# A two-block transformer layer kernel: the setup of the first block is reordered over the engines, and two loads move to the end of its first stage

### Which function is being tuned?

```python
def first_block(x, c, w_ada, b_ada, w_in, b_in, ...):
    # hybrid_layer: LN(x) * (1 + scale(c)) + shift(c); projection by w_in;
    # hyena branch and dilated attention branch; gates; w_out; residual with gate(c)
...
s = jnp.einsum('bdnqhe,bdnkhe->bdnhqk', qb, kw).astype(jnp.float32) * (E ** -0.5)
s = s - slopes[:, None, None] * dist[:, None]
s = jnp.where(valid[:, None], s, -jnp.inf)
lse = jax.nn.logsumexp(s, axis=-1)
...
```

### Which lines change?

In `front`: the load of the first weight tile is issued behind three loads of small rows; the loads of w_ada start after the second quarter of x instead of the third; the rests of weight tiles 0 and 1 move from VectorE to GpSimd, and ScalarE rounds both tiles before the columns 3 to 7 are taken. ScalarE normalises the second half of x (`deviations(1)`) ahead of the modulation rows and the second layer's sine instead of behind them, and VectorE computes its reciprocals inside its second network layer, after that layer's first operation. VectorE modulates both halves of x (before: ScalarE the second half), and ScalarE puts the first four decays between its roundings. At the end of `front` the weight loads 21 to 26 go ahead of the store of the hyena output and the loads of `dist`. The first scaling of `dist` moves from VectorE's end of `front` into `dilated_attention`, behind all four copies of value rows and ahead of the first score unit, which before came behind the first copy.

```diff
--- before.py
+++ after.py
@@ -251,7 +251,7 @@
     posT, hA, kk = (K.at(SLOT[5] + S * n, S) for n in range(3))
...
     late = K.at(SLOT[5] + 4 * CH, 2, 2, CH)
-    gate_row, gate_bias, cond = K.at(SLOT[5] + 7 * CH, 256), K.at(SLOT[5] + 6 * CH, 256), K.at(SLOT[5] + 6 * CH + 256, KT, 32)
+    gate_row, gate_bias, cond = K.at(SLOT[5] + 4 * CH, 256), K.at(SLOT[5] + 6 * CH, 256), K.at(SLOT[5] + 6 * CH + 256, KT, 32)
     o = HT_HI
...
     w4_first, bias_first = K.at(SLOT[5], CH), K.at(SLOT[5] + CH, CH)
@@ -314,7 +314,6 @@
         mod_done, mod_taken, col_done, modT_ready, hyc_ready = s("mod_done"), s("mod_taken"), s("col"), s("modT"), s("hyc")
...
         tr_done, xt_taken, hT_ready, h_hi, h_rest = s("tr"), s("xt"), s("hT"), s("h_hi"), s("h_rest")
-        h1_mod = s("h1_mod")
         f_mm, dec_ready, f_ready, hl_ready, hs_mm, hs_ready = s("f_mm"), s("dec"), s("f_ready"), s("hl"), s("hs_mm"), s("hs")
...
         w_hi, w_rest, proj_mm, p_ready, conv_done, t_done, row_ready = s("w_hi"), s("w_rest"), s("proj"), s("p"), s("conv"), s("t"), s("row")
@@ -347,10 +346,10 @@
                     sp.dma_start(wf[HD * d:HD * d + HD, n, HD * d:HD * d + HD], io[name][0]).then_inc(small_in, 16)
...
             load_x(3)
-            load_w(0)
             sp.dma_start(rows[0:72, 0, :], io["b_in"].rearrange("o (n p) -> (o n) p", p=P)).then_inc(row0_in, 16)
...
             sp.dma_start(rows[108:120, 0, :], io["conv_b"].rearrange("o (n p) -> (o n) p", p=P)).then_inc(row0_in, 16)
+            load_w(0)
             load_w(1)
...
             sp.dma_start(tcol, io["times"]).then_inc(decay_in, 16)
@@ -395,15 +394,13 @@
             for l in range(8):
...
                 load_matrix("inv", l)
-            for T in range(15, 21):
+            for T in range(15, T_ALL + 1):
                 load_w(T)
+            sp.wait_ge(gate_in, 16)
             sp.wait_ge(y_ready, 4)
...
                 sp.dma_start(K.at(BIAS, 2, 1536)[:, h, :], io["dist"]).then_inc(K.dist_in, 16)
-            for T in range(21, T_ALL + 1):
-                load_w(T)
-            sp.wait_ge(gate_in, 16)
 
...
         def _(pool):
@@ -412,7 +409,7 @@
             def load_chunk(i):
...
 
-            pool.wait_ge(x_in[2], 16)
+            pool.wait_ge(x_in[1], 16)
             for i in range(4):
...
 
@@ -424,6 +421,8 @@
             pool.wait_ge(mod_done, 1)
...
             load_chunk(5)
+            rest(0)
+            rest(1)
             pool.wait_ge(bias_in, 64)
...
             nc.gpsimd.tensor_tensor(gate_row, gate_row, gate_bias, ALU.add).then_inc(gate_sum, 1)
@@ -657,21 +656,10 @@
                 act.wait_ge(tr_done, n + 1)
...
 
-            def modulate(n):
-                act.wait_ge(modT_ready, 1)
-                act.wait_ge(xt_taken, 16)
-                for k in range(2 * n - 8, 2 * n - 6):
-                    v = hT[:, k, 512:1024]
-                    last = nc.scalar.activation(v, v, ACT.Identity, bias=modT[:, k:k + 1], scale=modT[:, 8 + k:9 + k])
-                last.then_inc(h1_mod, 1)
-
             def round_h(n):
...
                 half = slice(h * 512, (h + 1) * 512)
-                if h == 0:
-                    act.wait_ge(hT_ready, n + 1)
-                else:
-                    act.wait_ge(h1_mod, c + 1)
+                act.wait_ge(hT_ready, n + 1)
                 nc.scalar.copy(K.h_parts[c][0][:, :, half], hT[:, 2 * c:2 * c + 2, half]).then_inc(h_hi, 1)
...
             def take_spectrum(stage, l):
@@ -759,31 +747,26 @@
             network(0)
...
                 take_columns(n)
+            round_weights(0)
+            round_weights(1)
             for n in range(3, 8):
                 take_columns(n)
-            round_weights(0)
+            deviations(1)
+            modulation_rows(0)
             network(1)
-            modulation_rows(0)
-            deviations(1)
             for n in range(8, 11):
...
                 take_columns(n)
-            round_weights(1)
             network(2)
-            round_h(0)
-            round_h(1)
-            for n in range(2, 5):
-                modulate(n + 2)
+            for n in range(8):
                 round_h(n)
-            modulate(7)
-            for n in range(5, 8):
-                round_h(n)
+                if n % 2:
+                    decays(0, n // 2)
             modulation_rows(2)
-            decays(0, 0)
             take_projection(0)
-            for t in range(1, NT):
+            for t in range(4, NT):
                 decays(0, t)
...
                 take_projection(T)
@@ -827,9 +810,11 @@
                 link(nc.vector.tensor_tensor(b, a, b, ALU.add))
...
 
-            def network(layer):
+            def network(layer, between=None):
                 dve.wait_ge(fn_mm, layer + 1)
                 link(nc.vector.tensor_scalar(kk, flat(PS[:, 0:2, :]), mlpc[:, layer:layer + 1], mlpc[:, 3:4], ALU.add, ALU.mult))
+                if between is not None:
+                    reciprocals(between)
                 reduced_sine_argument(nc, link, hA, kk, posT, signal=arguments)
...
             def statistics(i):
@@ -957,8 +942,9 @@
                 axpy(two((6, 2), (6, 6)), two((3, 3), (3, 5)), R2, two((4, 6), (6, 6)))
...
             def modulate(n):
-                for k in range(2 * n, 2 * n + 2):
-                    v = hT[:, k, 0:512]
+                h, c = n // 4, n % 4
+                for k in range(2 * c, 2 * c + 2):
+                    v = hT[:, k, h * 512:(h + 1) * 512]
                     ins = nc.vector.tensor_scalar(v, v, modT[:, 8 + k:9 + k], modT[:, k:k + 1], ALU.mult, ALU.add)
...
 
@@ -968,11 +954,6 @@
                 half = slice(h * 512, (h + 1) * 512)
...
                 nc.vector.tensor_tensor(lo[:, :, half], hT[:, 2 * c:2 * c + 2, half], hi[:, :, half].bitcast(fp32), ALU.subtract).then_inc(h_rest, 1)
-
-            def rest_of_weights(T):
-                dve.wait_ge(w_hi, T + 1)
-                hi, lo = w_parts[T]
-                nc.vector.tensor_tensor(lo, w_slots[:, T, :], hi.bitcast(fp32), ALU.subtract).then_inc(w_rest, 1)
 
...
             ready = Count(rows_ready)
@@ -992,9 +973,7 @@
             variances(1)
...
             link(nc.vector.tensor_copy(cols1, PS[:, 7, 0:N_COLS1]), ready)
-            network(1)
-            rest_of_weights(0)
-            reciprocals(1)
+            network(1, between=1)
             b_hy, taps = cols1[:, COL_HY // P:COL_HY // P + 12], [cols1[:, 72 + 12 * j:84 + 12 * j] for j in range(3)]
...
             axpy(edge[:, :, 1], taps[2], -1.0, b_hy, ALU.mult)
@@ -1011,13 +990,12 @@
             link(nc.vector.tensor_scalar(modT[:, 8:16], modT[:, 8:16], 1.0, None, ALU.add), Count(modT_ready))
...
             modulate(0)
-            for n in range(1, 4):
+            for n in range(1, 8):
+                if n == 4:
+                    dve.wait_ge(xt_taken, 16)
                 modulate(n)
                 rest_of_h(n - 1)
-            for n in range(3, 8):
-                rest_of_h(n)
-                if n == 5:
-                    rest_of_weights(1)
+            rest_of_h(7)
             convolve(0)
...
                 filter_rows(0, t)
@@ -1080,10 +1058,6 @@
                 dve.wait_ge(p_ready, GHY + c + 1)
...
                 link(nc.vector.tensor_tensor(x2[:, c, :], x2[:, c, :], ghy[c], ALU.mult), y)
-            dve.wait_ge(K.dist_in, 32)
-            for h in range(2):
-                bias = K.at(BIAS, 2, 1536)[:, h, :]
-                nc.vector.tensor_scalar(bias, bias, -8.0 * SLOPES[h], None, ALU.mult)
 
...
 SLOPES = [2.0 ** (-(h + 1)) for h in range(8)]
@@ -1580,27 +1554,26 @@
                 nc.vector.tensor_copy(vrows[:, tiles[0]:tiles[-1] + 1, :].rearrange("p a b -> p (a b)"),
...
 
-            def scale_distances():
+            def scale_distances(j):
                 for h in range(2):
-                    link(nc.vector.tensor_scalar(bias[:, h, :], bias[:, h, :], SLOPES[2] / SLOPES[0], None, ALU.mult))
+                    link(nc.vector.tensor_scalar(bias[:, h, :], bias[:, h, :], -8.0 * SLOPES[h] if j == 0 else SLOPES[2] / SLOPES[0], None, ALU.mult))
 
             dve.wait_ge(K.yhy_out, 16)
-            take_value_rows(0, 0)
-            take_scores(0, 0)
-            for n in range(1, len(V_JOBS)):
+            for n in range(len(V_JOBS)):
                 take_value_rows(0, n)
+            dve.wait_ge(K.dist_in, 32)
+            scale_distances(0)
             for j in range(pairs):
...
                 for u in range(UNITS):
-                    if j or u:
-                        take_scores(j, u)
+                    take_scores(j, u)
                     take_probabilities(j, u)
...
                     dve.wait_ge(s_taken, 2 * UNITS * (j + 1))
-                    scale_distances()
+                    scale_distances(j + 1)
                 dve.wait_ge(exp_done, UNITS * (j + 1))
```

### What does the profiler show before the change?

How to read it: one execution, slowest core, us unless ns; L and a number is a source line. 1 busy time by engine, 2 the same in 40 slices (tenths; PEclk the granted TensorE clock), 3 DMA queues, 4 the chain that set the end, 5 groups by cost and what they waited for, 6 DMA issues and landing times. The chain is left out here.

```text
span 2138.4 us, 23688 instructions
## 1 busy us (share of the span) xinstructions
PE 2045.8 (96%) x9647; PEld 1536.8 (72%) x9647; DVE 1070.8 (50%) x1773; ACT 642.7 (30%) x1058; POOL 263.9 (12%) x134
## 2 busy tenths in 40 slices
PE   4898999999999999999999999999999989999997
PEld 2554557588777777777777888677857756889875
DVE  6789979780122322422321323799873334541445
ACT  4632122122233333332333421112224433340332
POOL 1010112012211111111111222000001200040000
PEclk9999999999999999999999999999999999999999
DMA  9211132213111111111112121522011210030100
GB/s 346 74 60 50 58 100 79 59 30 118 40 30 41 30 51 30 40 40 40 30 41 89 50 59 33 207 76 94 11 23 50 64 69 11 11 144 15 63 36 40
DMA packets 128278, 135.40 MB, mean 63 GB/s; under 512 B 14732, under 2 KB 107479, under 8 KB 127131
## 3 DMA queue, kind: packets, MB, share of 16 engines
q1 hardware_dynamic: 122877, 111.71, 16.5%
q0 software_dynamic: 5152, 22.15, 2.8%
q10 hardware_dynamic: 142, 0.03, 0.0%
HBM read 116.90 MB, written 15.80 MB: 62 GB/s over the span
## 5 line engine op out<-in xcount | busy, mean ns | idle before, releaser
L175 PE MATMUL banks<-h_hi,fr_w_rest 128*128 128x512 f32 x1152 | 466.0, 404 | 11.5 <-DVE h_rest L970 6.4
L176 PE MATMUL banks<-h_rest,fr_w_hi 128*128 128x512 f32 x1152 | 451.5, 392 | 0.0
L177 PE MATMUL banks<-h_hi,fr_w_hi 128*128 128x512 f32 x1152 | 451.1, 392 | 0.0
L175 PEld LDWEIGHTS banks<-h_hi,fr_w_rest 128*128 128x128 f32 x1152 | 217.4, 189 | 81.6 <-issue 35.4
L177 PEld LDWEIGHTS banks<-h_hi,fr_w_hi 128*128 128x128 f32 x1152 | 217.3, 189 | 47.4
L176 PEld LDWEIGHTS banks<-h_rest,fr_w_hi 128*128 128x128 f32 x1152 | 217.6, 189 | 42.7 <-issue 1.2
L1575 DVE COPY arena<-banks 128x768 f32<-128x768 f32 (+1 forms) x64 | 52.8, 825 | 368.4 <-PE banks L1336 368.4
L1256 POOL TENSOR_TENSOR fr_w_rest<-arena,fr_w_hi 128x1024 fp32r<-128x1024 f32 x45 | 107.5, 2389 | 523.7 <-ACT fr_w_hi L1419 523.7
L1442 ACT ACTIVATE arena<-banks,arena 128x512 f32<-128x512 f32 x92 | 63.2, 687 | 262.3 <-PE banks L177 262.2
L824 DVE SCALAR_TENSOR_TENSOR arena<-arena 128x1024 f32<-128x1024 f32 (+4 forms) x120 | 135.1, 1126 | 4.1
L512 PE MATMUL banks<-arena 128*128 128x512 f32 x256 | 117.2, 609 | 8.5 <-issue 4.4
(11 more groups left out here) (365 smaller groups left out, 3418.7 us busy)
## 6 DMA issues: line engine op xcount, KB each, us to landing
arena<-in_w_in SPq DMA_DIRECT2D x80, 512.0 KB, 3.9
arena<-in_w_ada POOLq DMA_DIRECT2D x6, 2048.0 KB, 18.1
arena<-in_w_out SPq DMA_DIRECT2D x10, 512.0 KB, 7.3
arena<-in_x SPq DMA_DIRECT2D x4, 1024.0 KB, 8.7
arena<-in_fwd SPq DMA_DIRECT2D x16, 256.0 KB, 2.9
filter_spectra<-arena POOLq DMA_DIRECT2D x2, 2048.0 KB, 7.6
arena<-in_inv SPq DMA_DIRECT2D x16, 256.0 KB, 2.6
arena<-filter_spectra SPq DMA_DIRECT2D x2, 2048.0 KB, 8.9
```

Of the source, the lines that this page charges most:

```text
L175: nc.tensor.matmul(out, ll, rh, start=start, stop=False)
L176: nc.tensor.matmul(out, lh, rl, start=False, stop=False)
L177: return nc.tensor.matmul(out, lh, rh, start=False, stop=stop)
```

### How long did it take before?

| what | value |
|---|---|
| median of 3 runs | 2140.15 us |
| the profiled execution: its own time | 2140.15 us |
| the profiled execution: span of the trace | 2138.4 us |
| TensorE matmul busy | 2045.8 us (96%) |
| VectorE busy | 1070.8 us (50%) |
| ScalarE busy | 642.7 us (30%) |
| GpSimd busy | 263.9 us (12%) |
| TensorE busy of the first 25, 50 and 75 us | 6.9, 20.2 and 38.8 us |
| DMA share, 5 to 50 us | 1.01 to 1.14 in each 5 us |
| mean of one exponential of a score unit (128x384 and the other form) | 556 ns |

### Faster or slower?

Run time went up by 1.0%.

The changed kernel took 2161.79 us (median of 4 runs, 2161.0 to 2164.12) against 2140.84 us for the kernel before beside it: a ratio of 1.0100, 95% interval 1.0083 to 1.0117, about 21 us slower. The span of its profiled execution is 2157.3 us against 2138.4. That execution took 2159.11 us, 2.7 us less than the median, so differences read from the traces come out some 2 to 3 us smaller than those of the medians.

What follows compares the result with a forecast made beforehand. TensorE, nearly always busy between two places, was taken to keep any shift of its start: -8.2 us at the first projection, +4.3 idle and +2 clock at attention, about -2 us in sum; forecast 2137.8 us, range 2132.5 to 2142.0.

Steps and rivals of the forecast that it cites:

- Normalising of the second half of x starts at about 34.8 us: Before the first projection: ScalarE normalises once columns 3 to 7 are taken, 7 us earlier; gain about 8 us.
- the way to slower: First stage: two weight tiles land several us late against earlier w_ada loads and hold ScalarE, distances late too; 2145 us; slower 0.11.
- The first projection then comes near 56 us: End of the first chain: third layer's arguments end near 52 instead of 58.8, so the projection starts near 56, before 64.55.
- VectorE gets 4 us of modulation, loses 2.5 us of weight rests to GpSimd, and just feeds TensorE: First stage: VectorE, at about 2.2 us for each of eight chunks, was said to just keep TensorE fed.
- The start of attention costs 4.3 us of idle TensorE and 2 us of clock: Attention's start: scaling, first maxima and exponentials delay probability transposes from 586.91 to near 591; 2 us added for lower clock.
- A shift of TensorE's start is kept: Between first projection and attention: TensorE is nearly always busy, so a shift of its start is kept.

### Why was the prediction wrong?

The prediction was 2137.8 us, no change; the kernel took 2161.8, some 21 us more than before. The main cause is that ScalarE, in program order, waits for weight tile 1 (8.94 us, behind 6.17 for tile 0) before it copies the transposed columns 3 to 7 out of the banks, and that this tile lands at 42.4 us (23.2 in the kernel before), because the w_ada loads start 4 us earlier and take the DMA engines. With only the start of the w_ada loads put back, the tile landed at 22.2 us and the changed kernel took 2143.8 us, 18 us less; with only the roundings put back behind those columns, 2146.9 us, 14 to 15 less. In the kernel before, these two parts alone cost 9 us (2150.3). Together they turn a late transfer into a wait of the engine that feeds TensorE, which then sat idle for 14.34 us. No run has both of them as before with the rest of the change in place.

- **Normalising of the second half of x starts at about 34.8 us, 7 us earlier than before, worth 8 us to the end.** This is the step that failed. The chain was summed with no wait at the two roundings, though they are DMA waits placed into ScalarE's order on DMAs that are full from 5 to 50 us; the wait stood only in the way to slower. Normalising started at 48.69 us and the first projection at 75.97 instead of 64.55. The mechanism behind the step is sound: with only the w_ada start put back, normalising started at 34.4 us. With the w_ada start, the weight rests and the start of attention as before, the parts of the change that were left (the earlier normalising and roundings, VectorE modulating both halves of x, the decays between the roundings) moved the first projection to 58.7 us, attention began 5.3 us earlier, and the kernel took 2134.4 us, 8.3 less than before (ratio 0.9961, 0.9946 to 0.9976).
- **The first projection then comes near 56 us.** It came at 58.4 and 58.7 in the two runs in which neither the tiles nor GpSimd held anything. The sum left out that the second modulation product needs the fourth w_ada load, started as in the kernel before in these two runs. In the second of them it landed at 46.1 us, TensorE started the product at 46.17 after 2.64 us without work, and ran it in 5.35 us at a lowered clock (3.66 at the full one).
- **The way to slower: both weight tiles land several us late and hold ScalarE, 2145 us, with a chance of 11% for all of slower.** The right event, with too small a size and too small a chance. It was not worked out from packets. Tile 1 landed 19 us later than before. When the w_ada queue and the queue of the small loads both had work, each moved 417 packets in 5 us, 1.65 MB and 0.22 MB: the tiles crept at about an eighth of the rate of w_ada. In the 5 us from 15 us on that second queue had moved 1.36 MB in the kernel before, 0.31 in the changed one. The tiles were issued at 8.7 and 9.1 us, not near 14. The table of distances, which the same sentence had landing late, landed in time.
- **VectorE gets 4 us of modulation, loses 2.5 us of weight rests to GpSimd, and just feeds TensorE.** That it feeds TensorE was right: behind the start of the first projection TensorE waited at most 0.4 us for it. That GpSimd takes 2.5 us off VectorE was counted as a gain and was none. While GpSimd computed the two rests in 4.65 us, one VectorE instruction took 6.11 us instead of 1.23, right on the path to the second sine. With w_ada put back, the same stretch (5.71 us instead of 0.69) left the first projection at 61.82 us; with the rests on VectorE too, it came at 58.36. In the end of the kernel this was worth about 2 us (ratios to before 1.0015 and 1.0006), not clear of noise.
- **The start of attention costs 4.3 us of idle TensorE and 2 us of clock.** Right in mechanism and near in size; its own terms give 4.0 to 4.1 (from 586.91 us to near 591). TensorE waited 5.08 us for the first exponentials. The load of the table of ScalarE, 1.28 us between the maxima and the exponentials, was not in the estimate. Behind the wait it ran 6 us at a granted clock of 0.56, 2.6 us. With that part alone put back, the changed kernel took 2154.6 us, 7.7 less by the ratios (5.4 between the traces).
- **A shift of TensorE's start is kept.** Nearly: 11.4 us at the first projection were 12.8 at the start of attention and, with what attention adds, 18.9 at the end. Of a gain of 5.8 us 5.3 were left at the start of attention, but of the 3.5 us that the rests on VectorE gave only 1.8, since the 5 us behind a later wait ran at a granted clock of 0.66 instead of 1.00.

The runs form a ladder, by their ratios to the kernel before (times 2141 us). With the w_ada start, the rests and the start of attention as before: 8.3 us faster. With attention's start as changed: 1.3 slower, a step of 9.6 (7.7 by the other pair that differs in it alone, 5.08 + 2.6 by the trace; the intervals cover both). With the rests on GpSimd as well: 3.2 slower, a step of 1.9. With the early w_ada start as well, which is the changed kernel: 21.4 slower, a step of 18.2, of which 15 us stand between the two traces. The last step is the main cause, and it is only that large because ScalarE's roundings stand where they wait for it.

### What carries over to other kernels?

Before an instruction that waits for a DMA is moved forward in an engine's program, find when its bytes land in the trace (issue plus the time to landing of the DMA view), not only that nothing waits for it now. Zero idle time in its old place hides how late it may be: with the roundings in their old places tile 1 landed at 46 us and nobody waited for it. A large load that starts earlier on full DMAs was paid for here by the loads of the other queue, with its eight times smaller packets: count packets of each queue, not bytes. Work handed to GpSimd was not free for VectorE here, where both read SBUF at that time; look for a VectorE instruction beside it that has grown by the length of GpSimd's.

### What did the runs show of the hardware that was not expected?

- Two busy DMA queues shared the engines by packets in these traces: in 5 us, 417 packets with 1.65 MB and 417 with 0.22 MB. Moving the start of the large loads by 4 us moved the landing of a half MB tile from 22.2 to 42.4 us.
- A VectorE instruction of 0.69 or 1.23 us took 5.71 or 6.11 us beside two GpSimd instructions of together 4.65 us, and 0.69 again once GpSimd was idle. By the rule of the Trainium skill, page "SBUF — State Buffer", section "SBUF: two separate sides", that the instruction that starts first holds the shared ports as a whole, VectorE, whose record starts 0.51 and 0.37 us ahead of GpSimd's, would run first, or get a turn at the latest between the two; in these rows it ended 0.56 and 1.09 us behind the second.
- TensorE's clock: after 5.08 us of waiting the next 6 us ran at a granted clock of 0.56, with the wait gone at 1.00.
- Two executions with the same wait can get different clocks behind it: behind a wait of 2.8 us near 110 us the next 5 us ran at 1.00 in one run and at 0.66 in another, which is 1.7 us.
